# Two matmuls of the feed-forward and MLP projections joined into one 512-column matmul, with the halves summed at evacuation

## The diff under test

The high and low parts of the normalised x get one tensor, `uhl`, side by side for each feature chunk. For the high weights one matmul with 512 moving columns takes both; the product of the high part lands in the first half of a bank, that of the low part in the second. The low weights still take the 256 columns of the high part, added to the first half. Each 128-column half of a unit has a bank of its own, so a unit takes two banks. The two halves are summed when they are evacuated: ScalarE copies the second half to SBUF, VectorE adds the first. Gate units use the bank pair `wide[0]` and up units `wide[1]`; MLP up units alternate. TensorE now waits for the evacuation of the gate before (`ff_g`) and the up before (`ff_ok`). The MLP loop has 2 turns of 6 blocks, and 3 blocks behind it.

```diff
-        uhi = sb("uhi", [P, KD, T], F32R)
-        ulo = sb("ulo", [P, KD, T], F32R)
+        uhl = sb("uhl", [P, KD, 2 * T], F32R)
+        uhi, ulo = uhl[:, :, 0:T], uhl[:, :, T:2 * T]
-        col = [ctx.enter_context(nc.psum_tensor(f"col{i}", [P, 512], F32)) for i in range(4)]
+        wide = [ctx.enter_context(nc.psum_tensor(f"wide{i}", [P, 2, 512], F32)) for i in range(2)]
+        col = [wide[i // 2][:, i % 2, :] for i in range(4)]
...
+            def mm_wide(u, n, c, f, start, stop):
+                cs = slice(c * P, c * P + P)
+                pe.matmul(col[2 * n + c][:], whi_v(u)[:, f, cs], uhl[:, f, :], start=start, stop=False)
+                return pe.matmul(col[2 * n + c][:, 0:T], wlo_v(u)[:, f, cs], uhl[:, f, 0:T], start=False, stop=stop)
+
+            def wide_features(u, n, between=None):
+                for c in range(COLS // P):
+                    for f in range(KD):
+                        mm = mm_wide(u, n, c, f, f == 0, f == KD - 1)
+                    if c == 0 and between:
+                        between()
+                mm.then_inc(used, 1)
...
+            pe.wait_ge(rb_sb, 1)
             open_acc()
-            pe.wait_ge(rb_sb, 1)
             with pe.Fori(0, LOOPS) as i:
                 for q in range(2):
...
                     pe.wait_ge(w_lo, gate.upto())
-                    col_features(gate, col[bank], uhi, ulo)
+                    pe.wait_ge(ff_g, 2 * i + q + 1)
+                    wide_features(gate, 0)
                     pe.wait_ge(w_lo, up.upto())
-                    col_features(up, col[bank + 1], uhi, ulo)
+                    pe.wait_ge(ff_ok, 2 * i + q + 1)
+                    wide_features(up, 1)
...
+            def ff_gate(q, count, gate):          # ScalarE
+                act.wait_ge(used, gate.upto())
+                act.activation(ff_e[q]..., wide[0][:, :, T:2 * T], ACT.Copy).then_inc(ff_b, 1)
                 act.wait_ge(ff_g, count)
                 act.activation(ff_h[q], ff_e[q], ACT.Sigmoid).then_inc(ff_act, 1)
+            def ff_up(q, up):
+                act.wait_ge(used, up.upto())
+                act.activation(ff_e[1 - q]..., wide[1][:, :, T:2 * T], ACT.Copy).then_inc(ff_c, 1)
...
                     split(a_unit(j + 2, i))
-                    ff_gate(b, 2 * i + q + 2)
+                    ff_gate(b, 2 * i + q + 2, a_unit(j, i))
                     split(a_unit(j + 3, i))
+                    ff_up(b, a_unit(j + 1, i))
                     ff_split(ff_h[b], b, 2 * i + q + 2)
...
-                def relu(s, up):
+                def low_half(s, n, up):
                     act.wait_ge(used, up.upto())
-                    act.activation(mlp_h[s], col[s][:], ACT.Relu).then_inc(ff_act, 1)
+                    act.activation(mlp_h[s]..., wide[n][:, :, T:2 * T], ACT.Copy).then_inc(ff_act, 1)
...
+            def scale_gate(q, count):             # VectorE
+                e = ff_e[q].rearrange("p (c t) -> p c t", c=2)
+                dve.wait_ge(ff_b, count)
+                link(dve.tensor_tensor(e, wide[0][:, :, 0:T], e, ALU.add))
+                dve.tensor_tensor(e, e, rnb[:]..., ALU.mult).then_inc(ff_g, 1)
+            def swiglu(q, count):
+                e, h = ff_e[q], ff_h[q]
+                v = ff_e[1 - q].rearrange("p (c t) -> p c t", c=2)
+                dve.wait_ge(ff_act, count)
+                dve.tensor_tensor(h, h, e, ALU.mult)
+                dve.wait_ge(ff_c, count)
+                link(dve.tensor_tensor(v, wide[1][:, :, 0:T], v, ALU.add))
+                dve.tensor_tensor(h, h, ff_e[1 - q], ALU.mult).then_inc(ff_ok, 1)
...
-                def square(s, count):
+                def square(s, n, count):
+                    h = mlp_h[s].rearrange("p (c t) -> p c t", c=2)
                     dve.wait_ge(ff_act, count)
-                    dve.tensor_tensor(mlp_h[s], mlp_h[s], mlp_h[s], ALU.mult).then_inc(ff_ok, 1)
+                    link(dve.tensor_tensor(h, wide[n][:, :, 0:T], h, ALU.add))
+                    dve.scalar_tensor_tensor(mlp_h[s], mlp_h[s], 0.0, mlp_h[s], ALU.max, ALU.mult).then_inc(ff_ok, 1)
```

More of the change, by code:

```diff
@@ L77 @@
 G_N = G_LAYER + LAYERS * LG_N
-LAYER_LINKS = 75
+LAYER_LINKS = 91
 L_FIRST = 8
@@ L308, in build @@
         ff_g = sem("ff_g")
+        ff_b = sem("ff_b")
+        ff_c = sem("ff_c")
         ff_act = sem("ff_act")
@@ L529, in col_features, with wide_features_after @@
                 mm.then_inc(used, 1)
-            def col_features_after(k, u, bank):
+            def mm_wide(u, n, c, f, start, stop):
[9 more added lines that the diff above has]
+                mm.then_inc(used, 1)
+            def wide_features_after(k, u, n):
                 for h in range(2):
@@ L537, in col_features_after @@
                                 pe.wait_ge(u_lo, feature_count(k, f))
-                            cs = slice(c * P, c * P + P)
-                            mm = mm3(bank[:, c * T:c * T + T], whi_v(u)[:, f, cs], wlo_v(u)[:, f, cs],
-                                     uhi[:, f, :], ulo[:, f, :], f == 0 and c == 0, f == KD - 1 and c == 1)
+                            mm = mm_wide(u, n, c, f, f == 0, f == KD - 1)
                         if h == 0 and c == 0:
@@ L769, in _ @@
             pe.wait_ge(w_lo, a_unit(A_FF).upto())
-            col_features_after(1, a_unit(A_FF), col[0])
+            wide_features_after(1, a_unit(A_FF), 0)
             pe.wait_ge(w_lo, a_unit(A_FF + 1).upto())
-            col_features(a_unit(A_FF + 1), col[1], uhi, ulo, between=lambda: spread_rn(col[3], 1))
+            wide_features(a_unit(A_FF + 1), 1, lambda: spread_rn(acc[3], 1))
+            pe.wait_ge(rb_sb, 1)
             open_acc()
-            pe.wait_ge(rb_sb, 1)
             with pe.Fori(0, LOOPS) as i:
@@ L777, in _ @@
                     gate, up, down = (a_unit(A_FF + 2 + 3 * q + r, i) for r in range(3))
-                    bank = 2 * ((1 + q) % 2)
                     pe.wait_ge(w_lo, gate.upto())
-                    col_features(gate, col[bank], uhi, ulo)
+                    pe.wait_ge(ff_g, 2 * i + q + 1)
+                    wide_features(gate, 0)
                     pe.wait_ge(w_lo, up.upto())
-                    col_features(up, col[bank + 1], uhi, ulo)
+                    pe.wait_ge(ff_ok, 2 * i + q + 1)
+                    wide_features(up, 1)
                     pe.wait_ge(w_lo, down.upto())
@@ L901, in _, with block @@
                 pe.wait_ge(w_lo, u.upto())
-                col_features_after(3 + 2 * l, u, col[0])
+                wide_features_after(3 + 2 * l, u, 0)
                 open_acc()
[L904 to L913, removed]
+                def block(q, turns, done):
+                    up, down = l_unit(l, L_MLP + 1 + 2 * (q % 3), turns), l_unit(l, L_MLP + 2 + 2 * (q % 3), turns)
+                    pe.wait_ge(w_lo, up.upto())
+                    wide_features(up, (1 + q) % 2)
+                    pe.wait_ge(w_lo, down.upto())
+                    pe.wait_ge(ff_lo, done + 1)
+                    rows(down, mid(mhi, q % 3), mid(mlo, q % 3), False, False)
+                done = FF_BLOCKS + MLP_BLOCKS * l
+                with pe.Fori(0, 2) as i:
+                    for q in range(6):
+                        block(q, 2 * i + q // 3, done + 6 * i + q)
+                for q in range(3):
+                    block(q, 4, done + 12 + q)
                 pe.wait_ge(w_lo, l_unit(l, L_UNITS - 1).upto())
@@ L1094, in _ @@
             deviations(1)
-            spread_rn(col[3], 1)
-            def ff_gate(q, count):
+            spread_rn(acc[3], 1)
+            def ff_gate(q, count, gate):
+                act.wait_ge(used, gate.upto())
+                act.activation(ff_e[q].rearrange("p (c t) -> p c t", c=2), wide[0][:, :, T:2 * T], ACT.Copy).then_inc(ff_b, 1)
                 act.wait_ge(ff_g, count)
                 act.activation(ff_h[q], ff_e[q], ACT.Sigmoid).then_inc(ff_act, 1)
+            def ff_up(q, up):
+                act.wait_ge(used, up.upto())
+                act.activation(ff_e[1 - q].rearrange("p (c t) -> p c t", c=2), wide[1][:, :, T:2 * T], ACT.Copy).then_inc(ff_c, 1)
             def ff_split(h, s, count):
@@ L1105, in ff_split @@
                 act.activation(mid(mhi, s), h.rearrange("p (c t) -> p c t", c=2), ACT.Copy).then_inc(ff_hi, 1)
-            ff_gate(0, 1)
+            ff_gate(0, 1, a_unit(A_FF))
+            ff_up(0, a_unit(A_FF + 1))
             ff_split(ff_h[0], 0, 1)
@@ L1185, in _, with block @@
                 done = FF_BLOCKS + MLP_BLOCKS * l
-                def relu(s, up):
+                def low_half(s, n, up):
                     act.wait_ge(used, up.upto())
-                    act.activation(mlp_h[s], col[s][:], ACT.Relu).then_inc(ff_act, 1)
+                    act.activation(mlp_h[s].rearrange("p (c t) -> p c t", c=2), wide[n][:, :, T:2 * T], ACT.Copy).then_inc(ff_act, 1)
                 split(l_unit(l, L_MLP + 1))
                 squares(3 + 2 * l)
-                relu(0, l_unit(l, L_MLP))
```

(49 more changed lines are left out.)

## What the kernel has to compute

```python
# first block, D_FF = 2816
h = rms_norm(x, norm2_g[l])
x = x + (jax.nn.silu(h @ w_gate[l]) * (h @ w_up[l])) @ w_down[l]
# second block, two layers, MLP_HIDDEN = 4096
u = rmsnorm(x, norm_mlp[l])
x = x + jnp.square(jax.nn.relu(u @ w_mlp_up[l])) @ w_mlp_down[l]
```

## Baseline

| | before |
|---|---|
| median time | 1086.68 us |
| profiled execution, its own time | 1086.87 us |
| span of the profiled execution | 1085.1 us |
| TensorE busy | 1058.1 us (98%) |
| VectorE busy | 660.0 us (61%) |
| ScalarE busy | 526.6 us (49%) |
| DMA | 185.09 MB, mean 171 GB/s |
| mean granted TensorE clock | 0.991 |

### One profiled run, no edit

The page is one execution under the profiler, slowest core; times in us unless marked ns, Lnnn a source line. Parts: engine busy times, 40 slices in busy tenths (PEclk is TensorE's granted clock), DMA queues, the critical chain, the costliest instruction groups (busy, mean ns, idle before and its releaser), DMA issues.

```text
span 1085.1 us, 19278 instructions
## 1 busy us (share of the span) xinstructions
PE 1058.1 (98%) x7628; PEld 974.4 (90%) x7628; DVE 660.0 (61%) x983; ACT 526.6 (49%) x679; POOL 69.7 (6%) x80
## 2 busy tenths in 40 slices
PE   6999999999998999999999999999999999999997
PEld 5986789999998999998898999889999989999996
DVE  5556766565556576768655545476767676554554
ACT  6345564443336534555634444365344556444443
POOL 0000000000000307100000000003080000000000
PEclk8999999999999999999999999999999999999999
DMA  9965236655464554249466562755632585566420
GB/s 290 198 193 201 97 103 228 193 173 181 159 200 148 175 177 137 78 144 303 152 201 190 180 202 94 232 158 165 184 117 79 191 275 159 191 190 197 160 91 39
DMA packets 141564, 185.09 MB, mean 171 GB/s; under 512 B 6378, under 2 KB 126784, under 8 KB 141504
## 3 DMA queue, kind: packets, MB, share of 16 engines
q1 hardware_dynamic: 141415, 184.22, 54.3%
q10 hardware_dynamic: 88, 0.04, 0.0%
HBM read 180.87 MB, written 1.56 MB: 168 GB/s over the span
## 4 chain that ended last, share of the span: by engine, by line
PE 92%; DVE 2%; ACT 2%; SPq 2%; DMA 2%; issue 1%; DVEq 0%
PE col L503 19%; PE col L505 19%; PE col L504 19%; PE acc L503 9%; PE acc L504 9%; PE acc L505 9%; SPq L424 1%; PE acc L644 1%; PE acc L678 1%; DVE wlo L1217 1%; DMA raw<-in_w_in 1%; PE acc L665 1%; DMA big<-cu 1%; ACT whi L928 1%; PE col L695 1%
## 5 line engine op out<-in xcount | busy, mean ns | idle before, releaser
L1217 DVE TENSOR_TENSOR wlo<-raw,whi 128x2048 fp32r<-128x2048 f32 (+1 forms) x179 | 390.1, 2182 | 207.0 <-ACT whi L928 206.0
L503 PE MATMUL col<-uhi,whi 128*128 128x256 f32 (+1 forms) x1392 | 398.4, 286 | 5.5 <-DVE ulo L1244 4.6
L504 PE MATMUL col<-ulo,whi 128*128 128x256 f32 (+1 forms) x1392 | 395.2, 284 | 0.0
L505 PE MATMUL col<-uhi,wlo 128*128 128x256 f32 (+1 forms) x1392 | 395.2, 284 | 0.0
L928 ACT ACTIVATE whi<-raw 128x2048 fp32r<-128x2048 f32 (+1 forms) x179 | 325.1, 1820 | 126.1 <-PE acc L505 74.1
L503 PEld LDWEIGHTS col<-uhi,whi 128*128 128x128 f32 (+1 forms) x1392 | 267.5, 192 | 10.0 <-issue 6.5
L504 PEld LDWEIGHTS col<-ulo,whi 128*128 128x128 f32 (+1 forms) x1392 | 267.6, 192 | 1.5
L505 PEld LDWEIGHTS col<-uhi,wlo 128*128 128x128 f32 (+1 forms) x1392 | 267.4, 192 | 0.0
L503 PE MATMUL acc<-whi,mhi 128*128 128x512 f32 x376 | 147.5, 392 | 0.4 <-DVE mlo L1308 0.3
L504 PE MATMUL acc<-wlo,mhi 128*128 128x512 f32 x376 | 146.8, 390 | 0.0
L505 PE MATMUL acc<-whi,mlo 128*128 128x512 f32 x376 | 146.3, 389 | 0.0
(11 more groups left out here) (247 smaller groups left out, 1020.2 us busy)
## 6 DMA issues: line engine op xcount, KB each, us to landing
raw<-in_w_in SPq DMA_DIRECT2D x52, 1024.0 KB, 5.4
raw<-in_w_mlp_up SPq DMA_DIRECT2D x32, 1024.0 KB, 5.7
raw<-in_w_mlp_down SPq DMA_DIRECT2D x32, 1024.0 KB, 4.9
raw<-in_w_gate SPq DMA_DIRECT2D x11, 1024.0 KB, 5.3
raw<-in_w_up SPq DMA_DIRECT2D x11, 1024.0 KB, 5.6
raw<-in_w_down SPq DMA_DIRECT2D x11, 1024.0 KB, 4.8
raw<-in_w_mix_out SPq DMA_DIRECT2D x8, 1024.0 KB, 5.7
raw<-in_w_out SPq DMA_DIRECT2D x4, 1024.0 KB, 9.8
```

Source lines behind the costliest of these rows:

```text
L503: pe.matmul(out, l_hi, r_hi, start=start, stop=False)
L504: pe.matmul(out, l_hi, r_lo, start=False, stop=False)
L505: return pe.matmul(out, l_lo, r_hi, start=False, stop=stop)
L1217: dve.tensor_tensor(wlo[:, u.buf, 0:size], raw[:, u.slot, 0:size], whi[:, u.buf, 0:size].bitcast(F32), ALU.subtract).then_inc(w_lo, 1)
```

## Expected

TensorE was taken as the bound: 864 matmul triples at 0.0131 us less give 11.3 us less, against 0.3 us allowed for new waits, so likeliest 1075.7 us, 8 in 10 between 1073.5 and 1080.5 us.

## Timing with the edit

Run time stayed within half a per cent, down by 0.47%.

The changed kernel takes 1081.16 us (median of 5 runs, 1079.52 to 1082.55) against 1086.61 us before: ratio 0.9953, 95% interval 0.9938 to 0.9967. It is 5.4 us faster, where 11 us were forecast, and its time lies 0.7 us above the forecast range.

What follows compares the result with a forecast made beforehand.

Steps and rivals of the forecast that it cites:

- TensorE bounds these stages: Feed-forward and MLP blocks: TensorE is the bound; a feed-forward block's matmuls should take 16.96 us of 16.98, no room for waits.
- A long matmul costs 0.227 us and a short one 0.120 us, so the pair costs 0.347 instead of 0.360 us, and 864 of them give 11.3 us: Feed-forward and MLP units: each triple of short matmuls becomes one long and one short, 0.0131 us less, 11.3 us in all.
- The added passes on ScalarE and VectorE are hidden: Feed-forward and MLP blocks: added copies and adds, 0.6 to 0.7 us each, fit in slack; VectorE works about 11 of 16.8 us.
- 0.3 us of new waits: Whole kernel: allowance for new waits on TensorE, as later weight splits eat slack, of which about 2 to 4 us is left.
- The way to slower: Feed-forward: delayed weight splits make each block wait 2.6 us, ten blocks cost 26 us, about 1101 us; slower by over 0.2%: 0.06.

## Review

### Why the prediction was right in direction and wrong in size

**Main cause of the measured 5.4 us.** TensorE is busy without a gap through the feed-forward and MLP blocks, and joining two 256-column matmuls into one of 512 columns takes a triple of matmuls from 0.360 to 0.353 us. The saving was reckoned as 0.013 us; it was about halved, because the long matmul now stands by turns with a short one, and 2.0 us more were lost at the starts of the three stages (feed-forward and the two MLPs). With the new evacuation (copy and add of the two halves) but three 256-column matmuls as before, the kernel took 1085.89 us against 1086.05 before, with blocks of 16.98 and 11.22 us as before: the joined matmul is the source of the whole gain.

**TensorE bounds these stages.** Right for the steady blocks. What was taken from the matmuls of a block came off the block, which went from 16.98 to 16.79 us, and to 16.61 us with the widths grouped, although VectorE and ScalarE did more.

**A long matmul costs 0.227 us and a short one 0.120 us, so the pair costs 0.347 instead of 0.360 us, and 864 of them give 11.3 us.** This step failed, in its size. The two durations were read in runs of matmuls of one width, and added up for a sequence that changes width at every step. There the pair takes 0.353 us, so half of the 0.0131 us is lost. With the eight long matmuls of a half unit (128 of its 256 hidden columns) put before its eight short ones, and nothing else altered, the kernel took 1077.35 us instead of 1081.16, and a pair 0.350 us including one turn. With the short matmul widened to 384 columns the pair took 0.407 us where 0.400 was estimated by interpolation, so the loss does not seem to need a short matmul of 256 columns. What in TensorE causes it was not found. The Trainium skill, page "TensorE: Matmul & The Clock Gate", section "Back-to-back issue gap", says that in a real stream the spacing is set by the weight load and the matmul together; it gives about 131 ns for 512 columns in such a stream, and for a single matmul at the higher clock N / 2.4 + 2.5 ns, by which 216 ns are the estimate. Neither agrees with this case, where 0.227 us were measured and decide. No run here separates the weight load from the matmul; the runs show that the spacing depends on the width of the neighbour.

**It could have been read before the change.** In the kernel before, a down unit (24 matmuls of 512 columns) follows 256-column matmuls:

```profile
235.00 0.40 PE L503 MATMUL acc<-whi,mhi 128*128 128x512 f32 x1
...
236.16 0.39 PE L505 MATMUL acc<-whi,mlo 128*128 128x512 f32 x1
```

The next unit starts at 240.47, so the 24 take 5.47 us; twelve of them later in the unit take 2.72 us, so 24 would take 5.44. The extra 30 ns stand right behind the turn from short to long: the first five take 236.16 - 235.00 = 1.16 us instead of 1.13. That turn came once in 16.98 us; the change made it come 32 times, though with about 6 ns each time, as the next short matmul follows at once.

**The added passes on ScalarE and VectorE are hidden.** Right in the steady blocks: with those passes alone a block stays at 16.98 us. The low part of a block was forecast to be ready some 5 us after its up unit ends instead of 2.6; it was ready at 255.23 + 0.69 = 255.92 us, 4.7 us after TensorE went on to the down unit at 251.21. The stretch from the scaling to it, of which 2.7 us more were reckoned, grew only from 7.52 to 255.23 - 247.11 = 8.12 us; the rest of the added work comes ahead of the scaling.

**0.3 us of new waits.** Wrong. The allowance was made from the slack of steady blocks. At the start of a stage the normalisation, the squares and the first splits stand ahead of the first block on VectorE, and there is no slack: TensorE waits for split weights 0.7, 0.9 and 0.9 us longer than before. From the first matmul of the first gate or up unit to the first down unit the stages take 27.49, 14.02 and 14.03 us instead of 26.92, 13.33 and 13.32. With the evacuation alone they take nearly as long (27.68, 14.04, 14.04), so that is its price, and the 128 triples that lie in the starts brought almost nothing. Moving a weight split ahead of the evacuation took the kernel to 1084.34 us, because TensorE then waited for the evacuation itself, 2.3 us in feed-forward.

**The balance of the two profiled executions.** Behind the starts lie nine feed-forward blocks at 0.19 us and twenty-eight MLP blocks at 0.11 us less, some 4.8 us; the starts take 2.0 us back, which leaves 2.8 us. The span fell by 4.4 us. Most of the rest, 1.6 us, is 1.1 us of idle time between the two layers, which the execution before had and that after had not; some 0.4 us lie ahead of feed-forward, where both kernels do the same work. Whether the change causes the former is open: both profiled kernels with the old evacuation had such idle time and the five with the new one did not, but the reshaped MLP loop alone does not remove it, since with it in the old kernel the idle time was 1.7 us and the time 1086.74 against 1085.83 us.

**The way to slower, each feed-forward block waiting for its splits, did not come.** In the steady blocks TensorE waited for no split. The tightest, of an up unit, was done at about 242.5 us (it starts at 240.24, and one takes 2.29 us), and TensorE took that unit at 245.56: 3 us were left.

### What to carry to other kernels

A duration read from a run of equal matmuls holds for a run of equal matmuls. When a change mixes widths, look for a place in the old trace where the width changes, and if dependencies allow, issue all of one width and then all of the other: here that order alone was worth 3.8 us. Slack measured in a loop's steady state says nothing of the first turn; reckon work added to the evacuation once more for each stage's start.

### What the runs showed of the hardware

The distance between matmuls was 0.120 us at 256 columns and 0.227 us at 512, in equal neighbours. By turns, 512 with 256 columns took 0.353 us (6 ns over the sum) and 512 with 384 columns 0.407 us (7 ns over the sum by interpolation). Eight of 512 and then eight of 256 took 2.80 us, 20 to 25 ns over. Behind 256-column matmuls the first five of 512 columns took 1.16 us, 30 ns over. The granted clock was 1.00 in all these stretches.

When a wait left TensorE busy for 0.72 us of 3 us, the granted clock stayed at 1.00 in the next microsecond and then was 0.56 and 0.59 in the four microseconds after, mostly its lower level of 1.2 GHz, while TensorE worked without a gap; pairs of 512 and 256 columns started 0.64 us apart there instead of 0.35. That start was 3.1 us longer, and the wait itself is 2.3 us of it.
